# A third of one weight unit per expert loaded by a transfer over eight DMA engines, with reordered first-unit products and halved near-score tiles

**Profiler page.** The page is one execution under the profiler, slowest core; times in us unless marked ns, Lnnn a source line. Parts: engine busy times, 40 slices in busy tenths (PEclk is TensorE's granted clock), DMA queues, the critical chain, the costliest instruction groups (busy, mean ns, idle before and its releaser), DMA issues.

```text
span 1337.2 us, 38310 instructions
## 1 busy us (share of the span) xinstructions
PE 1304.1 (98%) x17582; PEld 915.3 (68%) x17582; DVE 492.9 (37%) x869; ACT 300.4 (22%) x477; POOL 66.6 (5%) x70
## 2 busy tenths in 40 slices
PE   7999999999999999999999999999999999999976
PEld 7999999878888885565565565565556565655543
DVE  6987878875444552102111112102121103012101
ACT  5454454555444450001000001001000001001001
POOL 1511111010000000000000000000000000000000
PEclk9999999999999999999999999999999999999998
DMA  9544454448666569999999999999999999999993
GB/s 356 205 163 154 156 190 163 154 151 299 251 251 220 189 252 368 404 400 414 419 417 419 420 417 419 419 417 419 420 417 419 419 417 419 419 418 419 419 412 142
DMA packets 65702, 442.73 MB, mean 331 GB/s; under 512 B 7856, under 2 KB 9776, under 8 KB 13440
## 3 DMA queue, kind: packets, MB, share of 16 engines
q1 hardware_dynamic: 62592, 434.92, 81.3%
q0 software_dynamic: 2512, 4.76, 1.1%
q10 hardware_dynamic: 432, 0.54, 0.1%
HBM read 437.57 MB, written 2.62 MB: 329 GB/s over the span
## 4 chain that ended last, share of the span: by engine, by line
PE 88%; DMA 5%; SPq 4%; DVE 1%; ACT 1%; issue 1%; ACTq 0%; DVEq 0%
PE bank L1808 50%; PE bank L464 10%; PE bank L466 10%; PE bank L465 10%; SPq L485 4%; DMA raw_more<-in_expert_units 2%; DMA y_raw<-in_expert_units 2%; PE bank L1830 2%; PE bank L1587 1%; PE bank L1569 1%; PE bank L1602 1%; PE bank L1786 1%; DMA qkT<-in_xT 1%; PE bank L1761 1%; PE bank L1577 0%
## 5 line engine op out<-in xcount | busy, mean ns | idle before, releaser
L1290 DVE TENSOR_TENSOR h<-sg,bank 128x256 f32<-128x256 f32 x56 | 23.6, 422 | 635.8 <-ACT sg L835 257.7
L412 DVE TENSOR_TENSOR w_lo<-raw,w_hi 128x2048 fp32r<-128x2048 f32 x70 | 161.1, 2304 | 58.1 <-ACT w_hi L407 58.0
L833 ACT ACTIVATE sg<-bank 128x256 f32<-128x256 f32 x56 | 21.5, 384 | 697.4 <-PE bank L1808 697.4
L407 ACT ACTIVATE w_hi<-raw 128x2048 fp32r<-128x2048 f32 x71 | 135.9, 1914 | 87.6 <-PE bank L466 84.2
L464 PE MATMUL bank<-w_hi,a_hi 128*128 128x256 f32 (+1 forms) x400 | 136.2, 340 | 1.0 <-DVE a_lo L1154 0.5
L466 PE MATMUL bank<-w_hi,a_lo 128*128 128x256 f32 (+1 forms) x400 | 133.7, 334 | 0.0
L465 PE MATMUL bank<-w_lo,a_hi 128*128 128x256 f32 (+1 forms) x400 | 133.6, 334 | 0.0
L1808 PE MATMUL bank<-w_raw,xg 128*32 128x256 f32 x2272 | 128.0, 379 | 0.9 <-DMA w_raw<-in_expert_units 0.9
L464 PE MATMUL bank<-a_hi,w_hi 128*128 128x256 f32 x384 | 111.5, 290 | 9.0 <-DVE w_lo L982 9.0
L465 PE MATMUL bank<-a_lo,w_hi 128*128 128x256 f32 x384 | 109.4, 285 | 0.0
L466 PE MATMUL bank<-a_hi,w_lo 128*128 128x256 f32 x384 | 109.4, 285 | 0.0
(11 more groups left out here) (265 smaller groups left out, 1718.8 us busy)
## 6 DMA issues: line engine op xcount, KB each, us to landing
w_raw<-in_expert_units SPq DMA_DIRECT2D x84, 1024.0 KB, 27.0
raw<-in_units SPq DMA_DIRECT2D x71, 1024.0 KB, 4.8
raw<-in_expert_units SPq DMA_DIRECT2D x60, 1024.0 KB, 26.6
raw_more<-in_expert_units SPq DMA_DIRECT2D x45, 1024.0 KB, 27.4
raw_late<-in_expert_units SPq DMA_DIRECT2D x45, 1024.0 KB, 27.4
extra<-in_expert_units SPq DMA_DIRECT2D x30, 1024.0 KB, 27.7
a_raw<-in_expert_units SPq DMA_DIRECT2D x28, 1024.0 KB, 27.2
aside_raw<-in_expert_units SPq DMA_DIRECT2D x15, 1024.0 KB, 27.5
```

The source lines that it names most:

```text
L407: nc.scalar.activation(w_hi[:, u % SPLIT, :], where, ACT.Copy).then_inc(hi_ready, 1)
L412: nc.vector.tensor_tensor(w_lo[:, u % SPLIT, :], home(u)[0], w_hi[:, u % SPLIT, :].bitcast(F32), ALU.subtract).then_inc(lo_ready, 1)
L833: last = nc.scalar.activation(sg[:, 0:2 * STRIP].rearrange("p (g c) -> p g c", g=2), gates, ACT.Silu)
L1290: last = nc.vector.tensor_tensor(h[:, 0:2 * STRIP].rearrange("p (g c) -> p g c", g=2), sg[:, 0:2 * STRIP].rearrange("p (g c) -> p g c", g= ...
```

**Starting point.**

| | before |
|---|---|
| median of 3 runs | 1341.1 us (1340.68 to 1342.05) |
| profiled execution | 1338.97 us, span 1337.2 us |
| TensorE busy | 1304.1 us (98%) |
| VectorE / ScalarE busy | 492.9 us (37%) / 300.4 us (22%) |
| main DMA queue | 434.92 MB in 62592 packets, 81.3% of 16 engines' span |
| expert units | issue to landing 26.5 to 28.4 us (medians per buffer) |

**Task.**

```python
def dilated_attention_mixer(h, w_qkv, w_o, cos, sin):
    qkv = (h @ w_qkv).astype(jnp.float32).reshape(B, S, N_GROUPS, 3, N_HEADS, HEAD_DIM)
    ...
    scores = jnp.einsum('bdhnqe,bdhnke->bdhnqk', qs, kb)   # group 0: window 128, dilation 1
...
def swiglu(h, w_gate, w_up, w_down):
    return (jax.nn.silu(h @ w_gate) * (h @ w_up)) @ w_down
def moe_swiglu(h, w_router, w_gate, w_up, w_down):
    logits = (hf @ w_router).astype(jnp.float32)
    top_val, top_idx = lax.top_k(logits, TOP_K)
    gates = jax.nn.softmax(top_val, axis=-1)
    ...
    y = swiglu(hf[tok], w_gate[e], w_up[e], w_down[e])
    return y * gate[:, None].astype(y.dtype)
```

**Patch.** Unit 36 of each expert (`SHARED`) is loaded by two transfers that count on the same semaphore: columns 0 to 1407 as before, and columns 1408 to 2047 with an outer dimension of eight on the source side. The host reorders these columns so that the buffer holds the same weights. The first attention unit goes through both halves for each arriving quarter. The near scores are computed by four matmuls of 64 columns in place of two of 128.

```diff
+SHARED = 36
+EVEN = 1408
...
+def landings_of(j):
+    return 2 if j == SHARED else 1
+
+def landings_before(n):
+    return sum(landings_of(_m % UE) for _m in range(n) if SLOT_OF[_m] == SLOT_OF[n])
...
+            def load_expert(j, e, home):
+                if j != SHARED:
+                    load(expert_source(j, e), home)
+                    return
+                where, landed, _value = home
+                src = expert_units[j, bass.ds(e, 1)].rearrange("a p n -> (a p) n")
+                sp.dma_start(where[:, 0:EVEN], src[:, 0:EVEN]).then_inc(landed, 16)
+                sp.dma_start(where[:, EVEN:UNIT], src[:, EVEN:UNIT].rearrange("(b a) n -> a b n", a=8)).then_inc(landed, 16)
...
-                load(expert_source(j, e), expert_home(i, j))
+                load_expert(j, e, expert_home(i, j))
...
-                        if u == 0 and pair == 0 and k % 2 == 0:
-                            pe.wait_ge(a_lo_ready, k + 2)
-                            if k < 6:
-                                pe.wait_ge(head_lo_ready, k // 2 + 1)
-                            else:
-                                pe.wait_ge(lo_ready, 1)
...
+            def first_unit(bank):
+                for q in range(4):
+                    pe.wait_ge(a_lo_ready, 2 * q + 2)
+                    if q < 3:
+                        pe.wait_ge(head_lo_ready, q + 1)
+                    else:
+                        pe.wait_ge(lo_ready, 1)
+                    for pair in range(2):
+                        into = bank[:, pair * SEQ:(pair + 1) * SEQ]
+                        for k in (2 * q, 2 * q + 1):
+                            hi, lo = halves(0, k * QW + pair * P, P)
+                            c = slice(k * SEQ, (k + 1) * SEQ)
+                            nc.tensor.matmul(into, hi, a_hi[:, c], start=k == 0 and pair == 0, stop=False, skip_group_check=True)
+                            nc.tensor.matmul(into, hi, a_lo[:, c], start=False, stop=False, skip_group_check=True)
+                            last = nc.tensor.matmul(into, lo, a_hi[:, c], start=False, stop=k == KD - 1, skip_group_check=True)
+                last.then_inc(unit_used, 1)
...
-                    for side in range(2):
-                        part = slice(side * HD, (side + 1) * HD)
-                        nc.tensor.matmul(ps[3 + side][:, 0:SEQ], qkT[part, c % 2, 0, 0, pair, t * P:(t + 1) * P],
-                                         qkT[part, c % 2, 1, 0, pair, :], start=True, stop=True)
+                    for half in range(2):
+                        own = slice(t * P + half * CLASS, t * P + (half + 1) * CLASS)
+                        for side in range(2):
+                            part = slice(side * HD, (side + 1) * HD)
+                            nc.tensor.matmul(ps[3 + side][half * CLASS:(half + 1) * CLASS, 0:SEQ], qkT[part, c % 2, 0, 0, pair, own],
+                                             qkT[part, c % 2, 1, 0, pair, :], start=True, stop=True)
...
+    low = expert_units[SHARED, :, :, EVEN:].reshape(E, 8, P // 8, UNIT - EVEN).transpose(0, 2, 1, 3).copy()
+    expert_units[SHARED, :, :, EVEN:] = low.reshape(E, P, UNIT - EVEN)
```

More of the change, by code:

```diff
@@ L106, in quarter_of @@
     return 2 * (kind == "up") + half
-def uses_before(n):
-    return SLOT_OF[:n].count(SLOT_OF[n])
+def landings_of(j):
+    return 2 if j == SHARED else 1
+def landings_before(n):
+    return sum(landings_of(_m % UE) for _m in range(n) if SLOT_OF[_m] == SLOT_OF[n])
 def groups_of(wide):
@@ L394, in expert_home @@
                 n = i * UE + j
-                slot, landings = SLOT_OF[n], uses_before(n) + 1
+                slot, landings = SLOT_OF[n], landings_before(n) + landings_of(j)
             else:
                 slot = j % AGAIN
-                landings = SLOT_OF.count(slot) + UE // AGAIN * (i - E) + j // AGAIN + 1
+                own = sum(landings_of(_j) for _j in range(slot, UE, AGAIN))
+                landings = sum(landings_of(_n % UE) for _n in range(MAIN) if SLOT_OF[_n] == slot)
+                landings = landings + own * (i - E) + sum(landings_of(_j) for _j in range(slot, j + 1, AGAIN))
             return ring[slot], ring_landed[slot], landings * 16
@@ L524, in _ @@
                         sp.wait_ge(unit_used, U_WO + ASIDE)
-                    load(expert_source(n, 0), expert_home(0, n))
+                    load_expert(n, 0, expert_home(0, n))
             released = {14: (unit_used, U_POOL),
@@ L1549, in _ @@
                         full_unit(n, unit_bank(n))
+                    elif n == 0:
+                        first_unit(unit_bank(n))
                     else:
```

**Estimate beforehand.** The prediction took the kernel as bound by its weight stream from about 540 us on. Gains of 6.1 + 0.3 + 1.0 = 7.4 us, rounded down for the second transfer's cost, gave 1334.5 us, range 1331.0 to 1342.0.

**After the run.** The edit cost 1.4% of the run time.

The changed kernel took 1359.8 us (1358.4 to 1361.0, 4 runs) beside 1340.9 us before: a ratio of 1.0138 with a 95% interval of 1.0126 to 1.0151, so 19 us slower, where 1334.5 us was forecast.

What follows compares the result with a forecast made beforehand.

Steps and rivals of the forecast that it cites:

- the forecast's condition: End of the weight stream: if the eight engines that end first take the load, last landing moves 1321 to 1315 us.
- the forecast shift: End of the weight stream: late engines' last landing moves from 1321 to 1315 us, the others' from 1304 to 1310.
- the 6.1 us: Weight stream: 160 KB less per late engine over eight experts, at 26.1 GB/s, claimed as a gain on the path.
- The sum: Whole kernel: 6.1 (stream) + 0.3 (first unit) + 1.0 (near scores) = 7.4 us gained, rounded down.
- the small changes: Before the stream: first attention unit by halves, 0.3 us, and near scores in halved tiles, 1 us, both gains.
- some time: Whole kernel: the 7.4 us gain was rounded down for the second transfer's cost.
- The first unit: Attention start: 12 products instead of 30 left after the last quarter, but unit 2 waits until 22.7 us; 0.3 us gained.
- The near scores' term: Attention steps: halved tiles may shorten the weight loads, estimated at 1 us gained over sixteen steps.
- The stated way to the slow side: Stream end: the eight are the late half, last landing 6.1 us later, less about 1 us: 1346 us; slower had 0.17.

**Why the prediction was wrong.**

The prediction was 1334.5 us (1331.0 to 1342.0), faster; the measured time was 1359.8 us, slower. The main cause is where the eight engines write: with 320 KB per expert sent by eight engines into partitions 0 to 63 the kernel took 1336.4 us, and with the same bytes into partitions 64 to 127 it took 1361.4 us. In the second case, as in the changed kernel, packets of the rest of the stream slow down while the transfer runs. That they do so because the eight crowd into partitions that other engines are writing at the same time is the explanation argued below; the 25 us are measured.

- The kernel is bound by its weight stream: right. In the 200 us from 1040 us on the DMA share is 1.01 both before and after, but at 418 GB/s before and 403 after, and a unit near the end of the stream lands at 1331 us where it landed at 1311.
- The change moves 20 KB per expert from each of eight engines to each of the others, priced at 26.1 GB/s per engine. This step failed first. It took an engine's rate as its own, wherever it writes, and put the slowing of packets at nothing. While the transfer of the first two experts runs, 8192-byte packets take 458 ns (median), against 312 ns where the same cut is made over sixteen engines. With 320 KB sent into the upper partitions by eight engines, nineteen in twenty of the 8192-byte packets took 507 ns or more (second expert's transfer, without its first and last half us), so the engines outside the eight slow down too. Packet time beyond the undisturbed durations rose from 5 to 24 us per engine over the stream. The undisturbed 2560-byte packet took 102 ns; in the changed kernel it took 155 and 169. That two engines then write through one place is the argument. The Trainium skill, page "DMA: Bandwidth & Descriptors", section "The descriptor swizzle", has engines 0 to 7 write the ports of partitions 0 to 63 and engines 8 to 15 those of 64 to 127 in a 128-partition transfer; section "Why a DMA increments its semaphore by 16 and not by 1" has a transfer over eight engines, issued as here, use the eight lowest. The runs agree with it: short packets of the eight engines took 196 ns into partitions 0 to 63, and 338 to 370 ns into the upper ones, with 8192-byte packets beside them at 576 ns, somewhat under twice as long.
- That all engines slow down fits a sentence of the same page, section "Back-pressure in remote DMA", written of transfers between cores: "a saturated destination SBUF port clogs the path back to the source SDMA engines and to any SDMA engines sharing that AXI path". That this happens here, in loads from memory on one core, is argued and not shown; no trace names an engine or a port.
- The eight engines that end first take the extra load (the forecast's condition): so for six of the eight, as far as the runs show. The kernel before has eight late engines, about 19 us behind. When the eight engines that don't carry the transfer had 12 us less to move, six of the late ones were freed and two weren't, so the transfer uses six early ones and two late ones. In the changed kernel the other six late engines end some 12 us ahead of these two, the forecast shift (twice 6.1 us). But the last landing belongs to the two, which have 6.1 us more to carry, not less. So the 6.1 us came out with the other sign. (160 KB at 26.1 GB/s are 6.3 us when a KB is 1024 bytes, as it is in these transfers; nothing turns on it.)
- The sum as the runs give it: 3.6 us gained by the small changes (alone, they take 1337.5 us), 6.1 us more load on the two last engines, and the rest of the 22.3 us that the transfer costs, 16 us, put down to slowed packets. The 16 us are a remainder and not a measurement; the packets' excess, 24 less 5, is 19 us, of the same size. With the 320 KB cut into four transfers, in which an engine writes four partitions at a time and half of the short packets run undisturbed, the kernel took 1354.1 us: by the same count 6.1 us and 10.5 us.
- The short rows and the second issue, for which the forecast held back some time, cost nothing that shows: with both transfers over sixteen engines the kernel took 1336.7 us, beside 1337.5 us with the small changes alone.
- The small changes, forecast at 0.3 + 1.0 us, were worth 3.6. The first unit behaved as forecast: the near scores then begin at most 0.2 us earlier. The near scores' term, 1.0 us, was too small. The tiles that follow started 0.63 us after them before and 0.48 us after, and the last of the sixteen steps begins some 3 us earlier.
- The stated way to the slow side, that the eight are the late half, with 1346 us, had two engines' worth of truth, but it priced only load. The larger part, packets slowed by where the eight engines write, was neither in the forecast nor in this way to the other side.

What stays open: why eight engines fall 19 us behind over the stream with equal bytes, which of the engines these are, and how a balancing transfer would do that uses early engines only and writes only where they write anyway. None of this was tried.

**What to carry to other kernels.**

A transfer confined to some of the DMA engines must be judged by where they write as well as by how much. In a saturated stream, 320 KB from eight engines cost 2 to 3 us per transfer when they went into all partitions or into 64 to 127 (in eight transfers some 16 us, and 25 us between the lower and the upper partitions), and the same bytes into partitions 0 to 63 cost nothing that shows. When the rate falls while the DMA share stays at 1.0, look at how long packets of one size take. And a half-busy tail says how many engines are late, not which; before shifting load, check that the set that takes it has none of them.

**What the runs showed of the hardware that had not been expected.**

- Engines with equal bytes drift apart steadily: in the kernel before, the first engine's landing of a unit leads the last one's by 2.2 us at 604 us, 9.2 us at 905 us and about 19 us at the end, split into eight and eight.
- Slowing at one set of partitions reaches packets that go elsewhere: with eight engines writing partitions 64 to 127, the 8192-byte packets beside them had a median of 576 ns. In the second expert's transfer, without its first and last half us, nineteen in twenty took 507 ns or more, against 309 ns or more with partitions 0 to 63, and these packets belong to units that fill all partitions.
- Cutting one unit of each expert into 5632- and 2560-byte rows is free on this stream (1336.7 against 1337.5 us), at 102 ns for 2560 bytes and 312 ns for 8192.
- Four near-score matmuls over 64 by 64 tiles took less than two over 64 by 128: weight loads of 131 ns instead of 184 ns, and 0.48 us instead of 0.63 until the next group starts.
